# A 576-byte table moved ahead of the residual in on-chip memory: where operands begin relative to the weights

### Which function is being tuned?

```python
def swiglu(h, w_gate, w_up, w_down):
    return (jax.nn.silu(h @ w_gate) * (h @ w_up)) @ w_down
...
    for layer in range(DEPTH):                       # first block
        h = rms_norm(x, ffn1_norm[layer])
        x = x + 0.5 * swiglu_ffn(h, ffn1_w_gu[layer], ffn1_w_down[layer])
        h = rms_norm(x, mix_norm[layer])
        p = h @ w_in_first                           # w_in_rest in the second layer
...
        x = x + merged @ w_out[layer]
        h = rms_norm(x, ffn2_norm[layer])
        x = x + 0.5 * swiglu_ffn(h, ffn2_w_gu[layer], ffn2_w_down[layer])
...
    for i in range(DEPTH):                           # second block
        mod = (c_act @ mod_w[i] + mod_b[i]).reshape(B, N_SUBLAYERS, 3, D)
        shift, scale, gate = mod[:, :, 0], mod[:, :, 1], mod[:, :, 2]
        h = modulate(rms_norm_2(x, norm_g[i, 0]), shift[:, 0], scale[:, 0])
        x = x + MACARON_WEIGHT * gate[:, 0, None, :] * swiglu(h, ffn_w_gate[i, 0], ffn_w_up[i, 0], ffn_w_down[i, 0])
```

### Which lines change?

The modulation table (144 floats on each partition, 576 bytes) is placed between split_halves and x, where it stood between the columns and the condition rows. x, h_split, squares, v_first, constants, level_masks and columns thereby begin 576 bytes later; what follows them, the arena included, stays in its place. 576 is 512 + 64. x has 8192 bytes and the weights' slots have 8192 each, so relative to the weights h_split begins 64 bytes past a multiple of 512, where before it began on one. hidden_split begins 448 bytes past a multiple of 512 from the weights, both before and after.

```diff
     raw = place("raw_units", [P, RAW_SLOTS, TPU * P])
     split = place("split_halves", [P, SPLIT_SLOTS, 2, HALF * P], F32R)
+    mod = place("modulation", [P, 144])
     x = place("x", [P, DT, T])
     h = place("h_split", [P, DT, 2, T], F32R)[:].rearrange("p c a t -> p a c t")
     pieces_at = at[0]
@@ -429,7 +430,6 @@
     const = place("constants", [P, NCONST])
     level_masks = place("level_masks", [P, len(LEVELS), 2, SUB], I8)
     cols = place("columns", [P, NCOLS])
-    mod = place("modulation", [P, 144])
     c_rows = place("condition_rows", [P, D])
```

### What does the profiler show before the change?

One profiled execution on the slowest core, in us unless ns is written; L12 is line 12 of the kernel. 1 busy time (PEld: TensorE's weight loads), 2 busy tenths in 40 slices (PEclk: granted clock), 3 DMA queues, 4 the chain that ended last, 5 costly groups with the idle time before them and its releaser, 6 DMA issues.

```text
span 2841.6 us, 52962 instructions
## 1 busy us (share of the span) xinstructions
PE 2764.1 (97%) x22276; PEld 2462.2 (87%) x22276; DVE 2132.9 (75%) x3179; ACT 1571.2 (55%) x2377; POOL 14.4 (1%) x23
## 2 busy tenths in 40 slices
PE   7999999999999999999999999999999999998999
PEld 7889888888888898788888888888888879998888
DVE  7877667688788787666788797667878876777764
ACT  6645644456555455544465565566546546666653
POOL 0000000000000000000000000000000000000000
PEclk9999999999999999999999999899999999999999
DMA  6774311246756743111557566433675764332454
GB/s 232 255 289 179 123 47 47 91 164 230 265 214 255 292 174 128 61 47 46 193 208 264 201 252 259 170 119 134 243 265 210 259 231 164 146 137 104 162 186 141
DMA packets 72910, 510.60 MB, mean 180 GB/s; under 512 B 8481, under 2 KB 9249, under 8 KB 11873
## 3 DMA queue, kind: packets, MB, share of 16 engines
q1 hardware_dynamic: 72672, 507.22, 48.8%
HBM read 506.13 MB, written 1.05 MB: 178 GB/s over the span
## 4 chain that ended last, share of the span: by engine, by line
PE 83%; DVE 10%; ACT 4%; issue 2%; DMA 1%; SPq 0%; DVEq 0%; ACTq 0%
PE solve_banks L2148 14%; PE solve_banks L2211 11%; PE solve_banks L2149 7%; PE linear_banks L2148 7%; PE solve_banks L2212 5%; PE linear_banks L2037 4%; PE linear_banks L2149 4%; PE linear_banks L2038 4%; PE linear_banks L2039 4%; PE linear_banks L2602 3%; DVE split_halves L1347 3%; PE linear_banks L2603 3%; PE linear_banks L2604 3%; PE solve_banks L2464 1%; PE linear_banks L2430 1%
## 5 line engine op out<-in xcount | busy, mean ns | idle before, releaser
L1347 DVE TENSOR_TENSOR split_halves<-raw_units,split_halves 128x1024 fp32r<-128x1024 f32 x806 | 972.1, 1222 | 314.2 <-ACT split_halves L933 311.8
L933 ACT ACTIVATE split_halves<-raw_units 128x1024 fp32r<-128x1024 f32 x806 | 841.6, 1054 | 436.7 <-PE solve_banks L2212 189.5
L2148 PE MATMUL solve_banks<-h_split,split_halves 128*128 128x512 f32 x1792 | 628.2, 394 | 3.3 <-DVE split_halves L1347 3.1
L2149 PE MATMUL solve_banks<-h_split,split_halves 128*128 128x256 f32 x1792 | 501.0, 280 | 0.0
L2211 PE MATMUL solve_banks<-hidden_split,split_halves 128*128 128x512 f32 x1408 | 498.2, 398 | 0.0
L2148 PEld LDWEIGHTS solve_banks<-h_split,split_halves 128*128 128x128 f32 x1792 | 335.8, 187 | 82.3 <-DVE split_halves L1347 2.4
L2212 PE MATMUL solve_banks<-hidden_split,split_halves 128*128 128x256 f32 x1408 | 395.6, 281 | 0.0
L2149 PEld LDWEIGHTS solve_banks<-h_split,split_halves 128*128 128x128 f32 x1792 | 338.1, 189 | 0.0
L2211 PEld LDWEIGHTS solve_banks<-hidden_split,split_halves 128*128 128x128 f32 x1408 | 264.7, 188 | 65.2
L2148 PE MATMUL linear_banks<-h_split,split_halves 128*128 128x512 f32 x896 | 314.9, 394 | 4.5 <-DVE split_halves L1347 4.5
L2212 PEld LDWEIGHTS solve_banks<-hidden_split,split_halves 128*128 128x128 f32 x1408 | 264.3, 188 | 0.1
(11 more groups left out here) (335 smaller groups left out, 4818.8 us busy)
## 6 DMA issues: line engine op xcount, KB each, us to landing
raw_units<-in_stream SPq DMA_DIRECT2D x403, 1024.0 KB, 4.8
raw_units<-in_mod_w SPq DMA_DIRECT2D x72, 1024.0 KB, 6.0
x<-in_x SPq DMA_DIRECT2D x4, 256.0 KB, 4.3
w2a<-in_w2a SPq DMA_DIRECT2D x2, 512.0 KB, 6.2
w_rows<-in_w SPq DMA_DIRECT2D x2, 512.0 KB, 8.0
bs_rows<-in_bs SPq DMA_DIRECT2D x2, 512.0 KB, 8.8
spatial_t<-in_ws_t SPq DMA_DIRECT2D x2, 512.0 KB, 10.0
out<-x SPq DMA_DIRECT2D x4, 256.0 KB, 4.3
```

What stands on the lines that cost most here:

```text
L933: nc.scalar.activation(split[:, n % SPLIT_SLOTS, 0, :], raw[:, item % RAW_SLOTS, (n % 2) * HALF * P:(n % 2 + 1) * HALF * P], ACT.Copy).the ...
L1347: V.tensor_tensor(split[:, n % SPLIT_SLOTS, 1, :], raw[:, item % RAW_SLOTS, (n % 2) * HALF * P:(n % 2 + 1) * HALF * P], split[:, n % SPLIT ...
L2148: M(pairs(banks[:, e, :]), s[:, 0, t], h[:, :, k, :], start=k == 0, stop=False)
L2149: ins = M(banks[:, e, 0:T], s[:, 1, t], h[:, 0, k, :], start=False, stop=k == DT - 1)
```

### What were the times without the change?

| | |
|---|---|
| time, median of 3 | 2850.39 us (2848.18 to 2853.56) |
| span of the profiled execution | 2841.6 us, 52962 instructions |
| TensorE matmuls busy | 2764.1 us, 97% (22276) |
| TensorE weight loads busy, beside the matmuls | 2462.2 us, 87% |
| VectorE busy | 2132.9 us, 75% |
| ScalarE busy | 1571.2 us, 55% |
| chain that ended last | TensorE 83%, VectorE 10%, ScalarE 4%, issue 2%, DMA 1% |
| HBM read | 506.13 MB, mean 178 GB/s with the 1.05 MB written |
| mean granted TensorE clock | 0.994 |

### What happened to the run time?

The kernel needs nearly the same time, 0.22% less.

The kernel with the table ahead of x takes 2844.26 us (median of 20 runs, 2838.7 to 2848.49), beside 2849.47 us before (20 runs, 2844.18 to 2855.61). The ratio is 0.9978, with a 95% interval of 0.9971 to 0.9985: 0.22% faster. That is 6.3 us of 2850; the two medians differ by 5.2. The prediction had the direction and more than twice the size, and its account of where the time would come from was wrong.

A forecast was written before the change was run, and what follows sets the result against it. The prediction took TensorE to bound the kernel. From 2850 us it took 14 us, two thirds of 21 us saved on 2688 pairs with h_split, giving 2836 us, 8 times in 10 between 2812 and 2869.

The forecast's parts named there:

- TensorE bounds the kernel: Whole kernel: TensorE is busy for 97% of the span and carries 83% of the chain of waits.
- Placement relative to the weights has a price: Matmul pairs: 346 ns with h_split at 0 past a multiple of 512, 354 ns with hidden_split at -64.
- The pair falls from 346 to 338 ns, 21 us saved, 14 of them kept: 2688 pairs with h_split moving: about 8 ns less each, 21 us saved, two thirds of it, 14 us, counted on.
- The trend: Pairs of 512 and 256 columns: cost falls steadily from -64 through 0 to +64, to about 338 ns.
- strongest way to the other side: Pairs with h_split: only distance counts, +64 as bad as -64, 2688 x 8 ns added, about 2872 us; slower by over 0.2%: 0.34.
- The single matmuls' cost stays unmoved: Some 4500 single matmuls with h_split, outside the pairs: cost taken as unmoved by the change.

### Why the prediction got the direction and missed the size and the reason

The main cause of the measured 0.22%: h_split begins 64 bytes past a multiple of 512 from the split weights instead of on one, and the 2352 attention matmuls that use h_split as weights then start 114.3 ns apart instead of 119.8. That and the other groups of three outweigh the pairs, which became slower. With the weights and h_split moved together they stayed at 119.8 ns, and with only the tensors behind h_split moved the kernel took 2850.49 us (ratio 1.0001); with h_split moved and x left in place it took 2843.96 us (0.9982).

The sum, as means of three profiles with h_split 0 or 256 bytes past a multiple of 512 (the kernel before, that with only the tensors behind h_split moved, that with h_split 256 past) and three with it 64 past (the change, that with x left in place, that with a shift of 64 bytes alone). Each group's distances from start to start are added up with the waits in them. A pair is a matmul of 512 columns and one of 256, a three is a group of three of 256:

```
                                          matmuls   at 0 or 256   at 64     difference
pairs with h_split moving                 5376      940.0 us      950.8     +10.8
threes with h_split moving                2208      294.1         290.1      -4.0
threes of attention, h_split as weights   2352      302.1         292.4      -9.7
other threes with h_split as weights       384       48.2          47.1      -1.1
pairs with hidden_split                   2816      497.7         497.6      -0.1
```

Together -4.1 us. Measured were 6.3 us by the ratio (4.3 to 8.3 by its interval), and 5.1 and 4.0 us for the two other kernels with h_split at 64.

- "TensorE bounds the kernel": right. It is busy for 97% of the span after as before, and the spans of the same profiles fell by 4.3 us on the mean (2845.9 to 2841.6), beside the 4.1 us of its matmuls. Single spans with h_split at 0 or 256 differ by up to 9 us, so that this agrees so closely is in part luck.
- "Placement relative to the weights has a price": right, though it was read from two different tensors. Moving the weights along with h_split gave h_split its old cadence back at the new address, and changed that of hidden_split, which had stayed in place.
- "The pair falls from 346 to 338 ns, 21 us saved, 14 of them kept": wrong in sign, and this is the step that failed. Pairs went up to 353.2 ns and lost 10.8 us. The trend was drawn through two points, hidden_split at -64 and h_split at 0. With h_split itself at 448 (-64) pairs took 353.2 ns, the same as at +64, so there is no trend through 0. The pairs did what the prediction had as its strongest way to the other side, +64 as bad as -64, but that way too had 8 ns a pair and nothing for the threes.
- The 346 ns of before was also not a level but one of two. Six of ten long stretches of pairs of the kernel before run at 347 ns and four at 353. The timeline of before has one of the latter at 1990 us, where five pairs take 1.77 us:

```profile
1989.71 0.40 PE L2148 MATMUL linear_banks<-h_split,split_halves 128*128 128x512 f32 x1
...
1991.48 0.40 PE L2148 MATMUL solve_banks<-h_split,split_halves 128*128 128x512 f32 x1
```

  The loss was therefore 4 to 5 ns a pair and not the 8 that the slower side of the prediction would have had (22 us): the quicker cadence was had only part of the time, and the change ended it.
- "The single matmuls' cost stays unmoved": wrong, and here lay the gain. 4944 matmuls in groups of three use h_split, and they returned 14.8 us. The trace of before had the hint: threes with h_split stood at 120 ns, those with yb_hi, an arena tensor 448 bytes past a multiple of 512 from the weights, at 113 (median). The prediction also counted some 4500 of these matmuls where there are 4944. The prediction compared the pairs of two tensors and never the threes.
- The direction came out right by luck: the pairs were forecast at -14 us and cost 10.8, the threes were forecast at nothing and gave back 14.8, and these two errors of opposite sign partly offset each other. A term for the pairs alone, of the right size, would have forecast a slower kernel.

What stays open is how fully the cadences account for the times: the listed groups give 4.1 us, 1 to 2 less than the medians and the ratio. With h_split at 448 the same five groups sum to 0.8 us more than before (pairs +10.8, threes with h_split moving -4.4, threes of attention -4.0, other threes -1.6), yet the kernel measured 3.4 us less (0.6 to 6.3): there the sum fails, and no run shows why. The kernel with the weights and h_split moved together fell to 2844.0 us (0.9979) too, of which its profile shows 3 us in hidden_split's pairs (351 ns where they were 353) and 2.6 us in pairs with h_split (937.4 us in all, against 940.0), with none in the threes (1.6 us more). So most of its gain lies in the pairs, and not where the change has its own. The profiles are single executions, and which stretches fall into 347 or 353 ns differs between them (5 or 6 of ten at 347 in the three with h_split at 0 or 256, 8 of ten with the weights moved along); that the latter is more than chance is not shown. Also open is which reads wait for which. That the reads of the weight load and of the moving operand hinder each other fits that only their relative place counts, but no run here separates the two.

### What carries over to other kernels?

Where every matmul loads its own weights and TensorE hardly waits, a reordering of the allocations can be a change of speed: take the start-to-start distance of each kind of matmul, at several stretches of the trace, before and after any change of layout. One shift can make one shape slower (pairs of 512 and 256 columns, 349 to 353 ns) and another quicker (threes of 256, 120 to 114), so forecast each shape apart, or try the few shifts that small tables allow at no cost in memory. And do not draw a trend through two tensors: measure one tensor at two places.

### What did the runs show of the hardware?

- Matmuls of 256 columns with their own weight load, back to back at a granted clock of 1.00, start 113, 118 or 120 ns apart for long stretches, depending on where the two operands stand relative to each other (h_split as weights: 113 to 114 at +64, 118 at 448, 120 at 0 and 256).
- The cadence is a repeating pattern, one of a few. With h_split at 0 the starts of the pairs, in ns (from the trace):

```
60 us    230 113 232 118 231 112 233 117     mean 347 a pair
1990 us  232 118 241 120 236 113             mean 353 a pair
```

  At +64 it is 231 118 233 123 237 118, again 353. Each stretch of 638 matmuls held one pattern: its four quarters agree to within 0.3 ns a pair in every profile. Pairs with hidden_split kept 353 ns in windows that moved 337 to 365 GB/s.
- The Trainium skill, page "TensorE: Matmul & The Clock Gate", section "Step-by-step: what each phase is for", says that TensorE has two independent read ports into SBUF and that loading the next tile's weights takes no read bandwidth from the running matmul. Here the pace of overlapped loads and matmuls was 114.3 ns with the distance between the two operands changed, and 119.8 ns with both moved together or with only other tensors moved. Two reads with no effect on each other would not make the pace depend on that distance. The measurement decides: the pace of load and matmul together moved by 5% with it, though which read waits for which is not shown.
